# A diffusion backbone in fp32r on one core: a third latent weight buffer, attention unrolled over single PSUM banks, pooling as banded matrices

**Profile.** The page is one execution under the profiler, slowest core; times in us unless marked ns, Lnnn a source line. Parts: engine busy times, 40 slices in busy tenths (PEclk is TensorE's granted clock), DMA queues, the critical chain, the costliest instruction groups (busy, mean ns, idle before and its releaser), DMA issues.

```text
span 2805.1 us, 45983 instructions
## 1 busy us (share of the span) xinstructions
PE 2616.2 (93%) x17507; PEld 2574.2 (92%) x17507; DVE 1606.0 (57%) x2742; ACT 918.2 (33%) x1369; POOL 831.6 (30%) x413
## 2 busy tenths in 40 slices
PE   6899999993899999998998999999999889999998
PEld 6799999993899999987888889999999889999997
DVE  5877567767773665654434346745656775323235
ACT  4133232232432332333332234323323434323232
POOL 0023334444333333412111122333344112333332
PEclk9999999996999999999999999999999899999999
DMA  7534344440142443411111111433434221222222
GB/s 272 195 104 162 123 136 150 150 158 17 61 157 98 135 141 129 165 62 65 46 40 37 38 57 57 143 113 127 142 121 158 83 68 53 73 71 74 75 75 76
DMA packets 84189, 294.96 MB, mean 105 GB/s; under 512 B 9760, under 2 KB 13280, under 8 KB 83808
## 3 DMA queue, kind: packets, MB, share of 16 engines
q1 hardware_dynamic: 77760, 283.15, 29.8%
q10 hardware_dynamic: 6304, 10.05, 1.0%
HBM read 290.23 MB, written 2.93 MB: 105 GB/s over the span
## 4 chain that ended last, share of the span: by engine, by line
PE 69%; DVE 12%; issue 9%; ACT 4%; POOL 3%; DMA 2%; ACTq 0%; SPq 0%; DVEq 0%; POOLq 0%
PE acc L665 65%; PE sacc L665 3%; POOL w_lo L530 2%; DMA raw<-in_stream 2%; DVE x L1980 1%; DVE first_products L2178 1%; DVE products L2022 1%; DVE rows L1856 1%; DVE rows L1849 1%; DVE h_lo L1872 1%; PE sacc L900 1%; DVE pt_lo L1898 1%; DVE rows L2009 1%; ACT w_hi L1233 0%; DVE scratch L2366 0%
## 5 line engine op out<-in xcount | busy, mean ns | idle before, releaser
L530 POOL TENSOR_TENSOR w_lo<-raw,w_hi 128x1024 fp32r<-128x1024 f32 (+3 forms) x317 | 719.1, 2273 | 1775.9 <-ACT w_hi L1233 1775.9
L665 PE MATMUL acc<-h_hi,w_hi 128*128 128x322 f32 x2880 | 904.9, 314 | 67.4 <-DVE x L2000 27.4
L665 PE MATMUL acc<-h_lo,w_hi 128*128 128x322 f32 x2880 | 900.1, 313 | 0.0
L665 PE MATMUL acc<-h_hi,w_lo 128*128 128x322 f32 x2880 | 899.3, 312 | 0.0
L665 PEld LDWEIGHTS acc<-h_hi,w_hi 128*128 128x128 f32 x2880 | 547.5, 190 | 74.3 <-issue 46.3
L665 PEld LDWEIGHTS acc<-h_lo,w_hi 128*128 128x128 f32 x2880 | 550.5, 191 | 0.2
L1233 ACT ACTIVATE w_hi<-raw 128x1024 fp32r<-128x1024 f32 (+2 forms) x283 | 293.0, 1036 | 779.8 <-PE acc L665 747.7
L665 PEld LDWEIGHTS acc<-h_hi,w_lo 128*128 128x128 f32 x2880 | 546.9, 190 | 0.0
L2022 DVE SCALAR_TENSOR_TENSOR products<-raw,cond 128x1024 f32<-128x1024 f32 x304 | 429.2, 1449 | 2.9 <-issue 2.5
L2077 DVE SCALAR_TENSOR_TENSOR conv<-acc,conv_w,conv 128x644 f32<-128x644 f32 x168 | 149.4, 889 | 367.5 <-ACT conv L1470 264.1
L665 PE MATMUL acc<-g_hi,w_hi 128*128 128x322 f32 x1120 | 350.0, 313 | 5.8 <-POOL w_lo L530 5.8
(11 more groups left out here) (255 smaller groups left out, 3693.0 us busy)
## 6 DMA issues: line engine op xcount, KB each, us to landing
raw<-in_stream SPq DMA_DIRECT2D x540, 512.0 KB, 3.3
x<-in_x ACTq DMA_DIRECT2D x1, 2576.0 KB, 15.0
cond<-in_cond ACTq DMA_DIRECT2D x2, 1024.0 KB, 5.4
out_y<-y ACTq DMA_DIRECT2D x2, 644.0 KB, 4.4
out_y<-y ACTq DMA_DIRECT2D x8, 161.0 KB, 2.8
rows<-in_rope ACTq DMA_DIRECT2D x1, 644.0 KB, 3.9
nyquist_raw<-in_nyquist ACTq DMA_DIRECT2D x1, 512.0 KB, 7.4
conv_w<-in_conv_w ACTq DMA_DIRECT2D x4, 88.0 KB, 2.9
```

Source lines behind the costliest of these rows:

```text
L530: done = nc.gpsimd.tensor_tensor(lo[:, cols], raw[slot][:, cols], hi[:, cols].bitcast(f32), ALU.subtract)
L665: done = nc.tensor.matmul(o, lhs[lp], rhs[rp][half], start=first and z == 0, stop=last and z == 2)
```

**Old kernel.**

| | us |
|---|---|
| median of 3 runs (lowest to highest) | 2812.45 (2800.29 to 2813.83) |
| the profiled execution | 2806.85 |
| its span, first to last instruction | 2805.1 |
| mean granted clock of TensorE in it | 0.972 |
| busy: TensorE, VectorE, ScalarE, GpSimd | 2616.2, 1606.0, 918.2, 831.6 |

**Reference program.**

```python
def pool_mix(h, w_pool, scale):            # 4 groups of 256 channels, windows 2, 4, 8, 16
    for g, w in enumerate(POOL_WINDOWS):
        lo = jnp.clip(t - w // 2, 0, T); hi = jnp.clip(t - w // 2 + w, 0, T)
        outs.append((cs[:, hi, g] - cs[:, lo, g]) / (hi - lo) - hg[:, :, g])
    return jnp.einsum('btgc,gcd->btgd', pooled, w_pool).reshape(B, T, D) * scale

def mla_latent(h, ctx_ckv, ctx_kpe, tabs, ...):   # 8 heads, 128 + 64 rotary; 768 query rank, 512 key rank
    q_nope, q_pe, c_kv, k_pe = mla_project(h, ...)      # norms of the two latents
    q_pe, k_pe = apply_axial_rope(...)
    k_nope, v = mla_expand(concat([ctx_ckv, c_kv]), w_ukv)
    return mla_attend(q_nope, q_pe, k_nope, kpe_all, v) @ w_o     # softmax over 128 + 512 keys
```

**Modification.**

1. Latents: a third pair of weight buffers, `w_third`, in the place of `cond`, which is idle then. Unit 2 is rounded into it in the tail of the FFN before and cut by GpSimd right after units 0 and 1. ScalarE rounds unit 6 on a new semaphore, `half_read`, after the first of the rotary key's two units.
2. Attention: the hardware loop is written out for four pairs. Results take single PSUM banks, `head_banks` giving each the banks that were used longest ago; keys and queries are two results of one half each, and a transposition of 5 tiles takes two banks. `pt_hi` and `pt_lo` hold two query tiles, and `weigh` multiplies both at once (256 columns). The projections of the next pair are put between the score tiles of the pair's second head; only the last head has fillers, 34, and 48 stand before the first rotary projection.
3. Pooling: h is made as before a Fourier layer. Stage 1 multiplies tokens x channels with `w_pool` (ten strips), stage 2 multiplies the result with banded matrices that contain window, edges and minus one (8 output tiles of 13 matmuls). The bands, 128 x 4 x 776 values (1552 KB), are loaded on ScalarE's queue at the layer's start, rounded by ScalarE, and their edge parts cut by GpSimd. FFN 1's first two units are rounded during the first two output tiles, and its fillers go from 56 to 48.

The core of the diff (the takes on ScalarE and VectorE in attention are put in the order of the products):

```diff
@@ pool_mix on TensorE
+                keep_busy(sacc[1][:, 1, :], IDLE_BEFORE_POOL)          # 28
+                for i, (pair, t) in enumerate(STAGE1_ORDER):
+                    pe.wait_ge(result_taken, r0 + i - 3 if i >= 4 else r0)
+                    for g in range(2):
+                        for k in range(2):
+                            c = 4 * pair + 2 * g + k
+                            pe.wait_ge(h_ready, n.chunk + (0 if t < 2 else KC) + c + 1)
+                            done = product([strip(i)[:, g * GROUP:(g + 1) * GROUP]],
+                                           [hh[:, c, first:first + P] for hh in (h_hi, h_lo)], ...
+                    if i == 1:
+                        second_statistics()
+                pe.wait_ge(bands_split, 1)
+                for m in range(KC):
+                    ...
+                    nc.tensor.matmul(bank[:, 0, 0:CTX], z_hi[0], band(CTX_BAND, CTX), start=True, stop=False)
+                    nc.tensor.matmul(bank[:, 0, 0:CTX], z_hi[0], edge(0, CTX), start=False, stop=False)
+                    nc.tensor.matmul(bank[:, 0, 0:CTX], z_lo[0], band(CTX_BAND, CTX), start=False, stop=True)
+                    add(0, SPLIT, z_hi[1], band(FIRST_BAND, SPLIT), first=True)
+                    add(SPLIT, LAT - SPLIT, z_hi[3], band(FIRST_BAND + SPLIT, LAT - SPLIT))
+                    add(0, REACH, z_hi[1], edge(P, REACH))
+                    ...
@@ pool_mix on ScalarE
+                take_stage1(0)
+                take_stage1(1)
+                root_half(1)
+                for c in range(KC):
+                    norm_chunk(layer, SH1, SC1, 1, c)
+                    if c in (0, 2):
+                        take_stage1(2 + c // 2)
+                act.wait_ge(bands_loaded, 16)
+                nc.scalar.activation(pool_hi[:], pool_raw[:], ACT.Copy).then_inc(bands_rounded, 1)
+                for i in range(EARLY_STAGE1, STAGE1):
+                    take_stage1(i)
+                for m in range(KC):
+                    act.wait_ge(result_taken, n.result + m + 1)
+                    square(x[:, m, :])
+                    if m < 2:
+                        round_ring(m, n.unit // SLOTS + 1, n.result)
@@ pool_mix on VectorE, after the same takes and norm steps
+                for m in range(KC):
+                    dve.wait_ge(result_ready, n.result + m + 1)
+                    for z, (cols, size) in enumerate(((CXS, CTX), (LTS, LAT))):
+                        done = nc.vector.scalar_tensor_tensor(x[:, m, cols], pool_bank(m)[:, z, 0:size],
+                                                              gate_pool[:, m, z:z + 1], x[:, m, cols], ALU.mult, ALU.add)
+                    done.then_inc(result_taken, 1)
+                    dve.wait_ge(summed, n.squared + m)
+                    add_square(row(SUM), n.squared + m, summed)
@@ latents
-                    unit_product(bank_halves(r - n.result), u, KC, h_of).then_inc(result_ready, 1)
+                    unit_product(bank_halves(r - n.result), u, KC, h_of, lhs=w_third if m == 2 else None
+                                 ).then_inc(result_ready, 1)
-                unit_product(bank_halves(r - n.result), u, 4, h_of, last=False)
+                unit_product(bank_halves(r - n.result), u, 4, h_of, last=False).then_inc(half_read, 1)
@@ latents on ScalarE
-                    ring(m + 2, r0 + m + 1)
+                    if m:
+                        ring(m + 2, r0 + m + 1)
-                ring(6, r0 + 5)
+                act.wait_ge(half_read, 1)
+                ring(6, None)
@@ attention on TensorE: weigh
-                            for z in range(tiles):
-                                done = product([acc[p][:, 0, 0:P]], ..., [[pt[:, z, :]] for pt in (pt_hi, pt_lo)], ...)
+                    size = 2 if t < 4 else 1
+                    for z in range(tiles):
+                        done = product([bank[:, 0:size * P]], ...,
+                                       [[pt[:, 0:size, key_tile(z)]] for pt in (pt_hi, pt_lo(q, hh))], ...)
@@ attention on TensorE: the order within pair q (the last pair has idle() in place of the next pair's projections)
+                    values(q, 2); scores(q, 0, 0); values(q, 3); scores(q, 0, 1); values(q, 0)
+                    transpose(q, 0, 0); scores(q, 0, 2); values(q, 4); transpose(q, 0, 1); values(q, 5)
+                    scores(q, 0, 3); weigh(q, 0, 0); transpose(q, 0, 2); scores(q, 0, 4); keys(q, 1)
+                    transpose(q, 0, 3); queries(q, 1); weigh(q, 0, 2); transpose(q, 0, 4); scores(q, 1, 0)
+                    weigh(q, 0, 4); scores(q, 1, 1); turned(q + 1, 0); transpose(q, 1, 0); scores(q, 1, 2)
+                    transpose(q, 1, 1); turned(q + 1, 1); scores(q, 1, 3); weigh(q, 1, 0); transpose(q, 1, 2)
+                    scores(q, 1, 4); keys(q + 1, 0); rotated(q + 1); transpose(q, 1, 3); queries(q + 1, 0)
+                    weigh(q, 1, 2); transpose(q, 1, 4); values(q + 1, 1); weigh(q, 1, 4)
```

More of the change, by code:

```diff
@@ L69, with head_units @@
 LATENT_SIZES = [UNIT] * RC + [UNIT // 2] * 2 + [UNIT] * QC
[L71 to L77, removed]
+def head_units():
+    order = [(0, "keys", 0), (0, "turned", 0), (0, "queries", 0), (0, "values", 0), (0, "keys", 1), (0, "queries", 1)]
+    for q in range(1, HEADS // 2):
+        order += [(q, "turned", 0), (q, "keys", 0), (q, "queries", 0), (q, "values", 0), (q, "keys", 1), (q, "queries", 1)]
+    return order
@@ new lines, in head_banks @@
+def head_banks(order):
+    used, banks, count = [-1, -1, -1, -1], {}, 0
+    for result in order:
+        _, name, which = result
+        size = 2 if name == "rotated" or name == "probs" and which[1] < 4 else 1
+        taken = sorted(range(4), key=lambda b: (used[b], b))[:size]
+        banks[result] = taken, max(used[b] for b in taken) + 1
+        for b in taken:
+            used[b] = count if name != "idle" else count - 1
+        count += name != "idle"
+    return banks
+HEAD_BANKS = head_banks(head_results())
@@ L296, in build_backbone @@
         cond = place("cond", [P, 2, D], f32, at[0] - 8 * D)
+        w_third = [place(f"w_third{p}", [P, UNIT], f32r, at[0] - 8 * D + 4 * UNIT * p) for p in range(2)]
         products_at = at[0] - 8 * D - 16 * UNIT
@@ L631, in _ @@
                 elif kind == "pool":
[L632 to L638, removed]
+                    pool_mix()
                 else:
@@ new lines, in keys, with turned, queries, rotated @@
+                def keys(q, hh):
+                    for z in range(2):
+                        project_unit(q, "keys", hh, RC, KHALF, ckv, z)
+                def turned(q, z):
+                    project_unit(q, "turned", 0, QC, HALF, cq, z, *((latent_ready, 1 + RC) if q == 0 and z == 0 else ()))
+                def queries(q, hh):
+                    for z in range(2):
+                        project_unit(q, "queries", hh, QC, HALF, cq, z)
+                def rotated(q):
+                    banks = open_banks(q, "rotated")
+                    pe.wait_ge(result_taken, r + head_place(q, "turned", (0, 1)) + 1)
+                    for b, bank in enumerate(banks):
+                        done = nc.tensor.matmul(bank[:, 0:HALF], perm[:], q_raw[:, b * HALF:(b + 1) * HALF],
+                                                start=True, stop=True)
+                    done.then_inc(result_ready, 1)
@@ new lines, in values @@
+                def values(q, t):
+                    u = n.unit + HEAD_UNITS.index((q, "values", 0))
+                    if t == 1:
+                        wait_unit(u)
+                    bank, = open_banks(q, "values", t)
+                    first = [0, LAT0, LAT0 + P, LAT0 + 2 * P, LAT0 + 3 * P, LAT1][t]
+                    for k in range(RC):
+                        done = product([bank[:, 0:2 * VH]], [c[:, k, first:first + P] for c in (ckv_hi, ckv_lo)],
+                                       [[w] for w in weights(u % SLOTS, k, 2 * VH)], k == 0, k == RC - 1)
+                    done.then_inc(result_ready, 1)
@@ L2441, in mla @@
                     nc.vector.memset(t[:], 0.0).then_inc(score_taken, 1)
[L2442 to L2446 removed]
+                attend()
+                n.result += len(HEAD_RESULTS)
+                n.rounded += len(HEAD_ROUNDED)
                 n.unit += 24
@@ new lines, in take_out @@
+                def take_out(q, hh, t):
+                    bank, = head_banks_of(q, "out", (hh, t))
+                    take(None, rounded + head_rounded(q, "out", (hh, t)),
+                         [(head_out(h_lo, q, hh, t), head_out(h_hi, q, hh, t), bank[:, 0:2 * P if t < 4 else P])])
+                take_keys(0, 0)
+                for z in range(2):
+                    take_turned(0, z)
+                take_queries(0, 0)
+                take_rotated(0)
+                rotated_lo(0)
```

879 lines of the change are left out of this document (498 added, 381 removed).

**Forecast.** TensorE, 93% busy, bounds the kernel, with pooling bound by VectorE's chain. Savings of 67 (attention), 10 (latents) and 27 us (pooling) sum to 104: 2806.85 - 104 = 2703 us, own range 2688 to 2716, wide range 2683 to 2740.

**After the run.** Run time went down by 3.0%.

The changed kernel takes 2724.46 us (median of 4 runs, 2722.93 to 2727.61) against 2809.84 us of the kernel before on the same chip: a ratio of 0.9702, 95% interval 0.9675 to 0.973. The profiled execution has a span of 2725.8 us, 79.3 less than before; 104 less were forecast.

What follows compares the result with a forecast made beforehand.

Steps and rivals of the forecast that it cites:

- Weighing: Attention: joining two query tiles, 16 calls at 1.90 us instead of 32 at 1.84, saves 28.5 us.
- Rival (c): Attention's weighing goes by columns, 256 costing twice 128; joining saves nothing, 2731 us; chance 0.03.
- Waits and hand-over: Attention: the four longest wait groups, 24.1 us, go; 7 us stay for products behind late ScalarE or VectorE.
- Rival (a): Attention becomes hand-over bound, VectorE and ScalarE late: 44 instead of 7 us remain, 2740 us; chance 0.16.
- Clock: Attention: the lowered granted clock costs 13 us; with the waits gone 11 us are saved.
- Rival (d): Attention: without fillers in three pairs the clock falls to 1.2 GHz; 2839 us with half there; chance 0.04.
- Fillers: Attention: 104 `keep_busy` matmuls take 15.2 us; only the last head's 5.0 us count after, saving 10.2.
- A period: Attention: each head pair takes about 65 us; the term is wrong if one takes over 72.
- Latents: Latent projections: two waits for `w_lo`, 6.5 us, and the slow groups of 48 matmuls after them go: 10 us saved.
- Pooling: Pooling layer: the first product of FFN 1 comes at 708.3 instead of 735.5: 27 us saved.
- Rival (b): Pooling gives nothing: bands, stage-1 takes and sums replace the windows' chain one for one, 2730 us; chance 0.08.
- The step that failed: Latents: SP's loads are as many, each slot free earlier.

Runs made afterwards that it cites:

- e4: e1 with the joined weighing taken apart into groups of 128 columns: 2735.33 us, ratio 0.9743 to the kernel before.
- e5: e1 without attention's fillers, all six counts 0: 2707.79 us, ratio 0.9653 to the kernel before.
- e6: e1 without the third latent weight buffer and without the early release by `half_read`: 2720.79 us, ratio 0.9687 to the kernel before.
- e8: e1 with the old pooling put back, its tail and 56 fillers included: 2735.51 us, ratio 0.9734 to the kernel before.
- e1: The changed kernel with head units counted once (24, not 96) in the function that places SP's special load order: 2713.38 us, ratio 0.9663 to the kernel before.
- e7: e1 with GpSimd's split of a weight unit in the FFNs of layers 0 to 2 cut into four instructions: 2701.44 us, ratio 0.9624 to the kernel before.
- e2: The kernel before with the same miscount of 72 units put into SP's load order: 2822.34 us, ratio 1.0058.
- e9: The kernel before with only e7's edit, GpSimd's split cut into four instructions: 2802.78 us, ratio 0.9988.
- e10: e7 with 14 fillers ahead of the second statistics of the latents and of FFN 2: 2702.11 us, ratio 0.9631 to the kernel before.
- e3: The changed kernel without any special load order in layer 2: 2719.85 us, ratio 0.9684 to the kernel before.

**Why the prediction was right, and which step failed.**

The time came out inside the stated range of 2683 to 2740, 21 us above the forecast, and above the 2688 to 2716 that the forecast had as its own. The part of the range where it fell was kept for rivals (a) to (c), and none of them happened, so there is luck in the number. The mechanisms and the sum of the parts were right; one step outside them failed.

- **Weighing**, 28.5 forecast: a joined call took 2.01 us, not 1.90, so 16 x (2 x 1.84 - 2.01) = 26.7. Rival (c) falls by e4.
- **Waits and hand-over**: 8.0 us left where 7 were taken; none for transposed probabilities is over 0.4 us (0.5 was the limit that I set), and 12.0 us of them have become 1.8. Rival (a), up to 44, falls: a period leaves 0.7 us in which TensorE isn't busy.
- **Clock** in attention: 0.95 over the first 37 us, 1.9 us lost, then 1.00; of the 13 before, 11 are gone, as taken, in this execution; the 0.95 is 0.82 to 1.00 in others of the same code. Rival (d) falls, even without any filler (e5). Its 272 us for attention after should be 274 (340.8 less 67), on which nothing hangs.
- **Fillers**: 10.2 taken as work removed. e5 shows that those left cost nothing that a run can tell. How much of the 10.2 those of before were worth was not tried.
- A period is 66.9 us, 65 were forecast: the joined calls have 0.1 us more each and single groups of 12 take 1.63 where half of before's 24 is 1.52. In all attention saved 65.4 of 67.
- **Latents**: 9.7 of 10, one wait for `w_lo` (1.9 us) left, no group of 48 over 7.4 us, the third included, which I left at 8.9. The rounding that moved into FFN 1's tail costs 1.2 us; I had bounded it by 1 and taken nothing. e6 shows both.
- **Pooling**: 29.6 against 27. Stage 1 ended 25.2 us after the tail (655.73 to 680.97) where I took 27.3; the loops of x, square and sum took 2.68 us in the mean (682.55 to 701.31, seven of them) where I took 2.7. Rival (b) falls by e8.
- **The step that failed** is the sentence on SP under the latents: "SP's loads are as many, each slot free earlier." They are as many, but not in the same order. I followed each queue that the diff moves a step past, and did not ask which unchanged code reads the list whose meaning it changed. That cost 18.0 us, 13.7 of which e1 gives back. Of 104 us the profiled spans show 79.3: the missing 24.7 are these 18.0, the 1.2 of the tail, the 4.9 up to FFN 0's tail, 0.4 in FFN 1 and 0.8 behind FFN 2 (2181.0 to 2805.1 before, 2101.0 to 2725.8 after), less 0.7 that the three parts gave more.

The version to keep is e7: the change with the count mended and GpSimd's split cut, 2701.44 us, 3.8% under the kernel before.

**What to carry to other kernels.**

When a change rewrites a table, look for every place that derives a position or a count from it, the planner of loads above all: a wrong order of loads stays correct and shows only as waits in a stage that nobody touched. Compare the two kernels stage by stage before explaining a shortfall, since three parts that gave all they promised looked like one that gave 80%. And where an instruction of VectorE takes twice or three times its usual time, look at what GpSimd is doing: cutting GpSimd's work into short instructions was worth 0.4% here.

**What was not expected of the hardware.**

- A product on VectorE that meets a split on GpSimd takes 2.7 to 3.5 us instead of 1.22, by which of the two starts first. In six executions without the cut a shift of 1.5 us, behind a lower granted clock some 15 us earlier, goes with two such meetings instead of one, and with about 5 us of FFN 2.
- The granted clock in the 9 us after the second statistics of FFN 2 was 1.00 in seven profiled executions (before, e2, e4, e5, e8, e9, e10) and 0.81 or 0.82 in five (after, e1, e3, e6, e7), with 21.1 us of TensorE work in the 23 us ahead in all but e10. What decides it no run here shows.
- Attention starts with the same code in after, e1, e3, e6, e7, e8 and e10. The granted clock in its first 37 us was 1.00 (e1), 0.95 (after, e3, e6), 0.91 (e7, e10) and 0.82 (e8), and attention took 313.2, 314.7, 316.2 and 317.4 us in the same order. So differences of up to 4 us in that stage can't be put down to an edit.
- At the full clock matmuls of 128 columns cost 0.117 us in a group of 30 (e4) and 0.123 in one of 15, those of 256 columns 0.134 (2.01 for 15), those of 322 in the latents 0.149 (7.17 for 48): two and a half times the columns for a quarter more time.
